# Pairing the narrow score tiles of two attention branches in one PSUM bank

## The chip, the cores and the metric

The kernel runs on the eight cores of one Trainium2 chip. Each core takes two of the sixteen sequences and does the whole layer for them; no data passes between cores. The metric is the device time in microseconds of the slowest core, as the median of several runs. The profile shows one execution on the core that took longest in it.

## The reference

One decoder layer on x of 16 x 2048 x 1024: a norm, one input projection, two mixers side by side (native sparse attention with 8 heads of 64 in 2 groups, and a gated delta rule with 4 heads of 128), an output projection, then a SwiGLU block with 2816 hidden columns and a final norm. The change touches two of the three branches of the sparse attention:

```python
s = einsum('bcghd,bngkd->bghck', q, k) * (64 ** -0.5)   # scores of the branch's keys
p = softmax(where(mask, s, -1e30))                       # selected: causal and in the 8 chosen blocks of 64 keys
o = einsum('bghck,bgckd->bcghd', p, v)                   # window: 0 <= t - kpos < 512
o_nsa = gate0 * o_cmp + gate1 * o_slc + gate2 * o_win
```

The third branch (compressed) scores 127 pooled keys; its weights give the importance from which the 8 blocks are chosen.

## The kernel before, in words

A core goes through stages, each closed by a barrier of all engines: norm, projections, a convolution stage, the **mixers** stage, output projection with the second norm, and the feed-forward stage; then the same for its second sequence. Only the mixers stage is touched.

In it, `mixers` (line 903) interleaves three generators on every engine: the attention (`pe_attn`, `act_attn`, `dve_attn`, `pool_attn`), the part of the delta rule that prepares a tile of 128 tokens (`pe_pre` ...) and the part that carries the state through it (`pe_scan` ...). A period of 11 slots (`NSLOT`) handles one tile of 128 tokens, and there are 17 periods, so 187 slots. Each half slot first takes one step of the delta rule and then `SHARE[half]` score tiles. `SHARE` (lines 892 to 900) deals the tiles out by weight, 128 a block of 128 query columns plus 120 a tile, so that they end nine slots before the last. The order on each engine is therefore written out by the program, and an engine that waits holds up all that stands behind it on its queue.

The attention works on query chunks c of 512 columns (four blocks of 128) and two groups g; one pair (c, g) is a plan k = 2c + g. A score tile of a head is 128 keys (partitions) by up to 512 queries. `nsa_plan` (line 65) lists them: for the selected branch (br 1) all key tiles up to the chunk's last, for the window branch (br 2) those from four before the chunk's first. With dq = key tile - 4c, a tile with dq > 0 lies on the causal edge and holds only blocks dq to 3; a window tile with dq < 0 holds only blocks 0 to dq + 4. So some tiles have 384, 256 or 128 columns. Each has a bank for itself.

What happens to tile n: TensorE multiplies keys and queries into one of the three score banks (line 943), adds the causal or the window mask with one more matmul of 128 columns (lines 945 to 948), ScalarE takes the exponential into one of five `s_PT` buffers (line 994), and three tiles later (`LAG`) TensorE multiplies each block of it with the values into one of two output banks (lines 957 to 960). It waits for the exponential of tile n - 3 before it writes the score bank (line 934), and for VectorE's reading of the output bank before a branch's first value matmul (line 956). When a branch of a head ends, VectorE divides by the row sum, applies the gate (lines 1010 to 1044) and GpSimd adds it up (`s_onsa`).

`nsa_schedule` (line 93) sets the order: the plan of k, with the four compressed tiles of k + 1 put in at positions 0, 4, 8 and 12; the squares for the norm at positions 6, 8, 10, 12, the normalisation (`rms`, `s_onbf`) at 14, the top-8 (`top`, lines 1045 to 1055) of k + 1 at 15, the transposes of the normalised output (`tp`, lines 972 to 981) at 24 and 28, and, at position `half`, the transposes of the selection (`sel`, line 970) that VectorE copies into the queries (line 1060). The transposes take an output bank too. The counts of positions are in tiles.

In the profile, helpers stand for their callers: L395 is any matmul, L398 any ScalarE activation, L401 and L405 VectorE's and GpSimd's.

Of the kernel before, what the change touches and what calls it, by code (L numbers as in the profile page):

```python
# [64 lines left out]
def nsa_plan(c, g):  # L65

    lanes = []  # L70
    for items in ([(h, br) for h in range(4) for br in (1, 2)],):
        lane = []
        for h, br in items:
            kts = list(range(0, 4 * c + 4)) if br == 1 else list(range(max(0, 4 * c - 4), 4 * c + 4))
            for n, kt in enumerate(kts):
                dq = kt - 4 * c
                lane.append((h, br, kt, dq, max(0, dq), 3 if br == 1 else min(3, dq + 4), n == 0, n == len(kts) - 1))
        lanes.append(lane)
    out = []
    for n in range(max(len(x) for x in lanes)):  # L80
        for lane in lanes:
            if n < len(lane):
                out.append(lane[n])
    return out


# [2 lines left out]
NPT = LAG + 2  # L89
# [3 lines left out]
def nsa_schedule():  # L93

    steps, late, free, of = [], [], [(b, None) for b in range(NOB)], {}  # L100

    def values(n, c, g, item):
        key = ("out", c, 4 * g + item[0], item[1])
        before = None
        if item[6]:
            of[key], before = free.pop(0)
        steps.append(("pv", n, c, g, item, of[key], before))
        if item[7]:
            steps.append(("out", c, g, item[0], item[1], of[key]))
            free.append((of[key], key))  # L110

    def passing(*key):
        bank, before = free.pop(0)
        steps.append(key + (bank, before))
        free.append((bank, key))

    n = 0
    for k in range(-1, 8):
        tiles = [(k + 1, (h, 0, 0, 0, 0, 3, True, True)) for h in range(4)] if k < 7 else []
        plan = [(k, item) for item in nsa_plan(k // 2, k % 2)] if k >= 0 else []  # L120
        half = len(tiles) + len(plan) // 2
        if plan:
            for h, tile in enumerate(tiles):
                plan.insert(4 * h, tile)
        else:
            plan = tiles
        for m, (k_, item) in enumerate(plan):
            steps.append(("st", n, k_ // 2, k_ % 2, item))
            late.append((n, k_ // 2, k_ % 2, item))
            n += 1  # L130
            if len(late) > LAG:
                values(*late.pop(0))
            if k >= 0 and m == half and k < 7:
                passing("sel", k + 1)
            if k > 0 and k % 2 == 0 and m in (6, 8, 10, 12):
                steps.append(("sq", k // 2 - 1, m // 2 - 3))
            if k > 0 and k % 2 == 0 and m == 14:
                steps.append(("rms", k // 2 - 1))
            if k > 0 and k % 2 == 0 and m in (24, 28):
                passing("tp", k // 2 - 1, (m - 24) // 4)  # L140
            if k >= 0 and m == 12 + LAG and k < 7:
                steps.append(("top", k + 1))
        if k == -1:
            while late:
                values(*late.pop(0))
            steps.append(("top", 0))
            passing("sel", 0)
    while late:
        values(*late.pop(0))
    steps += [("sq", 3, tq) for tq in range(4)] + [("rms", 3)]  # L150
    passing("tp", 3, 0)
    passing("tp", 3, 1)
    return steps, n


def build_program(tables, learning):
# [240 lines left out]
    def act(e, out, in_, func, **kw):  # L397
        return e.activation(out=out, in_=in_, func=func, **kw)  # L398
# [490 lines left out]
        return RECB[n % NREC]  # L889


    cols = [(step[4][5] - step[4][4] + 1) * 128 + 120 for step in SCHED if step[0] == "st"]
    SHARE, done, upto = [], 0, 0
    for half in range(2 * NSLOT * (NT + 1)):
        upto = min(sum(cols), sum(cols) * (half + 1) / (2 * (NSLOT * (NT + 1) - 9)))
# [27 lines left out]
    def pe_attn(e, s):  # L923
        for at, step in enumerate(SCHED):
            if step[0] == "st":
                if at:
                    yield
                _, n, c, g, item = step
                h, br, kt, dq, lo, hi, first, last = item
                hh = 4 * g + h  # L930
                c0, c1 = lo * 128, (hi + 1) * 128
                st = ps[STB[n % NST]]
                if n >= NST:
                    a_act.wait_ge(e, ("exp", s, n - NST))
                if br == 0:
                    mm(e, st[:], kcT[g][0:96, :], QK[0:96, hh, c * 512:(c + 1) * 512], True, False)
                    m_ = mm(e, st[:], ident, cmpmask[:, c * 512:(c + 1) * 512], False, True)
                else:
                    if br == 1:
                        a_dve.wait_ge(e, ("sel", s, 2 * c + g))  # L940
                    diag = dq >= 0
                    edge = br == 2 and dq + 4 <= 3
                    m_ = mm(e, st[:, c0:c1], QK[0:96, 6 + 2 * br + g, kt * 128:(kt + 1) * 128], QK[0:96, hh, c * 512 + c0:c * 512 + c1],
                            True, not (diag or edge))
                    if diag:
                        m_ = mm(e, st[:, dq * 128:(dq + 1) * 128], ident, causal, False, True)
                    if edge:
                        m_ = mm(e, st[:, (dq + 4) * 128:(dq + 5) * 128], ident, anti, False, True)
                m_.then_inc(*a_pe.up(("st", s, n)))
            elif step[0] == "pv":  # L950
                _, n, c, g, item, ob, before = step
                h, br, kt, dq, lo, hi, first, last = item
                width = 65 if br else 97
                a_act.wait_ge(e, ("exp", s, n))
                if before:
                    a_dve.wait_ge(e, before_event(s, before))
                for tq in range(lo, hi + 1):
                    rhs = Vtok[:, kt, (br - 1) * 2 + g, :] if br else vca[g][:]
                    m_ = mm(e, ps[OUTB[ob]][:, tq * width:(tq + 1) * width], PT[n % NPT][:, tq * 128:(tq + 1) * 128], rhs,
                            first and tq == lo, last and tq == hi, True)  # L960
                m_.then_inc(*a_pe.up(("pv", s, n)))
                if last:
                    a_pe.at["out", s, c, 4 * g + h, br] = a_pe.n
            elif step[0] == "sel":
                _, k, ob, before = step
                a_dve.wait_ge(e, ("selb", s, k))
                if before:
                    a_dve.wait_ge(e, before_event(s, before))
                for tq in range(4):
                    t = e.transpose(psb[OUTB[ob]][0:96, tq * 128:(tq + 1) * 128], selb[:, tq, :], ident)  # L970
                t.then_inc(*a_pe.up(("selT", s, k)))
            elif step[0] == "tp":
                _, c, half, ob, before = step
                a_dve.wait_ge(e, ("onbf", s, c))
                if before:
                    a_dve.wait_ge(e, before_event(s, before))
                for tq in range(2):
                    for k in range(4):
                        t = e.transpose(psb[OUTB[ob]][:, (tq * 4 + k) * 128:(tq * 4 + k + 1) * 128],
                                        onbf[:, 2 * half + tq, k * 128:(k + 1) * 128], ident)  # L980
                t.then_inc(*a_pe.up(("tp", s, c, half)))
        yield

    def act_attn(e, s):
        for at, step in enumerate(SCHED):
            if step[0] == "st":
                if at:
                    yield
                _, n, c, g, item = step
                c0, c1 = item[4] * 128, (item[5] + 1) * 128  # L990
                a_pe.wait_ge(e, ("st", s, n))
                if n >= NPT:
                    a_pe.wait_ge(e, ("pv", s, n - NPT))
                act(e, PT[n % NPT][:, c0:c1], ps[STB[n % NST]][:, c0:c1], AF.Exp, scale=0.125).then_inc(*a_act.up(("exp", s, n)))
            elif step[0] == "sq":
                _, c, tq = step
                a_pool.wait_ge(e, ("sum", s, c))
                a_dve.wait_ge(e, ("cmpout", s, c))
                if c:
                    a_dve.wait_ge(e, ("onbf", s, c - 1))  # L1000
                a_act.wait_ge(e)
                act(e, junk2[:], onsa[c % 2][:, tq, :], AF.Square, accum_out=fst[:, tq:tq + 1]).then_inc(*a_act.up(("sq", s, c)))
        yield
# [789 lines left out]
```

## Time and profile before

| | us |
|---|---|
| runs of the kernel, median (lowest to highest) | 2835.78 (2835.41 to 2838.67) |
| the profiled execution, own time | 2834.88 |
| its span on the slowest core | 2833.4 |
| mixers stage, first sequence | about 348 to 880 |
| mixers stage, second sequence | about 1750 to 2283 |

The own time holds 1.5 us more than the span, and the median of the runs lies 0.9 us above it. The cores' spans are 2818.8 to 2833.4 us. A stage is read best by its stretch of time: the page's shares are means over stages that differ. In the views a wait is put down to the engine that came last.

### The profile page before, as it was taken

To read this page: it belongs to the slowest core of one execution; us is meant where nothing else is said; L and a number is where in the kernel's file an instruction comes from. 1 tells how busy PE (TensorE), PEld (TensorE's weight loads), DVE (VectorE), ACT (ScalarE), POOL (GpSimd) and SP (SyncE) were. 2 spreads that over 40 slices of the span, in tenths; PEclk is the share of its full clock that TensorE was granted. 3 is DMA by queue.
4 is the path that set the end of the run, shared out by engine and by line. 5 is a ranking of instruction groups with operands and counts; after the bars stand their busy time and mean duration, and the time that the engine had idled before them with its cause. 6 is when DMAs were issued, how large, how long until landed. Compare 5 with 4: busy or idle time off the path is not lost.

```text
span 2833.4 us, 53104 instructions; the slowest of 8 cores (2818.8 to 2833.4 us)
## 1 busy us (share of the span) xinstructions
PE 2314.1 (82%) x17716; PEld 1308.7 (46%) x17716; DVE 1438.0 (51%) x2825; ACT 1325.6 (47%) x2751; POOL 627.4 (22%) x879
## 2 busy tenths in 40 slices
PE   1887867777786999999929877676887779999997
PEld 1543345555563444444415333555665544444443
DVE  3558577777764422211254584777777553222122
ACT  3558546777783211111245683566787722112111
POOL 0201124443441121011002011343344411210100
PEclk9989978989997999999959898898999989999999
DMA  8001100000005775353280020000000076743522
GB/s 199 19 8 24 16 5 6 6 6 6 6 10 144 184 114 93 117 77 53 97 199 1 12 27 8 5 5 6 6 6 9 6 214 136 115 99 103 78 53 90
DMA packets 65689, 167.53 MB, mean 59 GB/s; under 512 B 8976, under 2 KB 9104, under 8 KB 64656
## 3 DMA queue, kind: packets, MB, share of 16 engines
q0 software_dynamic: 40176, 77.85, 18.4%
q1 hardware_dynamic: 25248, 86.27, 9.2%
q8 instruction: 151, 2.47, 0.4%
q14 instruction: 114, 0.93, 0.1%
HBM read 208.37 MB, written 33.55 MB: 85 GB/s over the span
## 4 chain that ended last, share of the span: by engine, by line
PE 61%; DVE 15%; issue 9%; ACT 6%; DMA 5%; POOL 3%; DVEq 1%; ACTq 0%; SPq 0%; POOLq 0%
PE ps L395 59%; DMA s_xt<-x 3%; DVE s_gacc L409 2%; DMA s_oxt<-x 2%; DVE s_gM L401 1%; DVE s_sm L401 1%; ACT s_PT L398 1%; DVE s_gSbf L401 1%; DVE s_Sst L401 1%; DVEq L59 1%; ACT s_gq L398 1%; ACT s_gxbuf L398 1%; ACT s_gacc L398 1%; ACT s_junk L398 1%; DVE s_impsum L401 1%
## 5 line engine op out<-in xcount | busy, mean ns | idle before, releaser
L398 ACT ACTIVATE s_PT<-ps 128x512 bf16<-128x512 f32 (+3 forms) x1152 | 519.3, 503 | 217.8 <-PE ps L395 211.3
L395 PE MATMUL ps<-s_hT,s_fwgu 128*128 128x512 bf16 x2816 | 613.0, 381 | 4.3 <-DVE s_hT L401 4.3
L395 PEld LDWEIGHTS ps<-s_hT,s_fwgu 128*128 128x128 bf16 x2816 | 276.5, 98 | 339.9 <-issue 10.9
L395 PE MATMUL ps<-s_QK 96*128 96x512 bf16 (+3 forms) x1088 | 365.9, 348 | 27.4 <-ACT s_PT L398 25.6
L401 DVE TENSOR_TENSOR s_factT<-ps,s_fsgt 128x512 bf16<-128x512 f32 x176 | 121.7, 692 | 487.3 <-PE ps L395 486.2
L398 ACT ACTIVATE s_fsgt<-ps 128x512 bf16<-128x512 f32 x176 | 105.2, 597 | 485.6 <-PE ps L395 485.5
L395 PE MATMUL ps<-s_fwd,s_factT 128*128 128x512 bf16 x1408 | 304.5, 379 | 0.0
L395 PE MATMUL ps<-s_Vtok,s_PT 128*128 128x65 bf16 x3296 | 285.3, 198 | 22.1 <-DVE s_onsa L401 14.0
L395 PEld LDWEIGHTS ps<-s_Vtok,s_PT 128*128 128x128 bf16 x3296 | 220.0, 101 | 125.0 <-issue 52.8
L395 PE MATMUL ps<-s_hT,s_gwb 128*128 128x512 bf16 x1024 | 242.4, 385 | 5.9 <-DVE s_nbeta L405 5.9
L409 DVE SCALAR_TENSOR_TENSOR s_gacc<-s_gxbuf,s_convw,s_gacc 128x512 f32<-128x512 f32 x288 | 213.2, 750 | 45.1 <-ACT s_gacc L398 24.7
L1400 POOL DMA_DIRECT2D s_fwgu<-wg x88 | 47.0, 534 | 761.9 <-PE ps L395 757.6
L395 PEld LDWEIGHTS ps<-s_fwd,s_factT 128*128 128x128 bf16 x1408 | 137.7, 98 | 166.2
L401 POOL TENSOR_TENSOR s_onsa<-s_onsa,s_tmpo 128x256 f32<-128x256 f32 x128 | 92.5, 723 | 439.8 <-DVE s_tmpo L401 439.8
L395 PE MATMUL ps<-s_cbf 128*128 128x128 bf16 (+1 forms) x768 | 188.3, 247 | 0.0
L398 ACT ACTIVATE s_fjunk<-s_fx3t 128x1024 bf16<-128x1024 f32 x32 | 33.8, 1057 | 254.9 <-DVE s_fx3t L401 254.9
L395 PEld LDWEIGHTS ps<-s_hT,s_gwb 128*128 128x128 bf16 x1024 | 95.3, 99 | 109.2 <-issue 14.1
L395 PEld LDWEIGHTS ps<-s_QK 96*128 96x128 bf16 x1088 | 110.6, 102 | 50.5 <-issue 39.1
L522 PE MATMUL ps<-s_cbf,s_hn 128*128 128x128 bf16 x256 | 32.4, 307 | 119.2 <-DVE s_hn L405 119.2
L401 DVE TENSOR_TENSOR s_fx3t<-ps,s_fx2t 128x512 f32<-128x512 f32 x64 | 44.2, 691 | 158.2 <-PE ps L395 158.2
L395 PE MATMUL ps<-s_wqk,s_hT 128*128 128x512 bf16 x512 | 119.1, 387 | 3.7 <-DVE s_gng L405 1.9
L401 DVE TENSOR_TENSOR s_gM<-ps,s_gM 128x512 bf16<-128x512 f32 x160 | 109.8, 686 | 14.9 <-PE ps L395 11.1
(219 smaller groups left out, 3734.0 us busy)
## 6 DMA issues: line engine op xcount, KB each, us to landing
s_fwgu<-wg POOLq DMA_DIRECT2D x88, 256.0 KB, 4.2
s_fwgu<-wu POOLq DMA_DIRECT2D x88, 256.0 KB, 5.2
s_xt<-x SPq DMA_DIRECT2D x32, 512.0 KB, 7.7
s_oxt<-x SPq DMA_DIRECT2D x32, 512.0 KB, 10.4
x2s<-s_ox2t SPq DMA_DIRECT2D x32, 512.0 KB, 7.7
s_fx2t<-x2s SPq DMA_DIRECT2D x32, 512.0 KB, 4.1
out<-s_fx3t SPq DMA_DIRECT2D x32, 512.0 KB, 2.9
s_fwd<-wd POOLq DMA_DIRECT2D x44, 256.0 KB, 6.3
```

The costliest lines, as they stand in the source:

```text
L59: e.wait_ge(self.sem, v)
L395: return e.matmul(out, lhsT, rhs, start=start, stop=stop, skip_group_check=skip)
L398: return e.activation(out=out, in_=in_, func=func, **kw)
L401: return e.tensor_tensor(out=out, in0=in0, in1=in1, op=op)
L409: return e.scalar_tensor_tensor(out=out, in0=in0, scalar=scalar, in1=in1, op0=op0, op1=op1)
L522: t = e.transpose(psb[6 + i % 2][:, k * 128:(k + 1) * 128], n_hn[i % 2][:, k * 128:(k + 1) * 128], ident)
L1400: e.dma_start(out=wgu[rg][:], in_=wg_d[u % NFC]).then_inc(*wgu_in[rg].up((s, u), 16))
```

## The change

The plan now gives tiles of several *pieces*. A piece is what a tile was: one key tile with its blocks lo to hi; its columns start at block `at` of the bank. Full tiles stay alone. Selected branch: the pieces dq = 1 (384 columns) and dq = 3 (128) share a tile, dq = 2 (256) is one. Window branch after the first chunk: -1, 0, then 1 with -4, -2 with 3 and -3 with 2, five tiles in place of eight; in the first chunk 0, then 1 with 3, then 2. The window branch's keys are no longer taken in ascending order. All tiles start at column 0 of their bank, one exponential covers all pieces, and every piece keeps its own score, mask and value matmuls. The position `half` of the selection transposes gets a floor of 21. The weight of a tile in `SHARE` goes by its blocks as before.

```diff
+    def piece(br, dq, at):
+        return (4 * c + dq, dq, max(0, dq), 3 if br == 1 else min(3, dq + 4), at)
+
     out = []
+    for h in range(4):
+        for br in (1, 2):
+            if br == 1:
+                tiles = [[dq] for dq in range(-4 * c, 1)] + [[1, 3], [2]]
+            elif c:
+                tiles = [[-1], [0], [1, -4], [-2, 3], [-3, 2]]
+            else:
+                tiles = [[0], [1, 3], [2]]
+            for n, dqs in enumerate(tiles):
+                pieces, at = [], 0
+                for dq in dqs:
+                    pieces.append(piece(br, dq, at))
+                    at += pieces[-1][3] - pieces[-1][2] + 1
+                out.append((h, br, pieces, at, n == 0, n == len(tiles) - 1))
...
-        half = len(tiles) + len(plan) // 2
+        half = max(len(tiles) + len(plan) // 2, 21)
...
-    cols = [(step[4][5] - step[4][4] + 1) * 128 + 120 for step in SCHED if step[0] == "st"]
+    cols = [step[4][3] * 128 + 120 for step in SCHED if step[0] == "st"]
...
+                    for kt, dq, lo, hi, at_ in pieces:
+                        diag = dq >= 0
+                        edge = br == 2 and dq + 4 <= 3
+                        m_ = mm(e, st[:, at_ * 128:(at_ + hi - lo + 1) * 128], QK[0:96, 6 + 2 * br + g, kt * 128:(kt + 1) * 128],
+                                QK[0:96, hh, c * 512 + lo * 128:c * 512 + (hi + 1) * 128], True, not (diag or edge))
+                        if diag:
+                            q_ = at_ + dq - lo
+                            m_ = mm(e, st[:, q_ * 128:(q_ + 1) * 128], ident, causal, False, True)
+                        if edge:
+                            q_ = at_ + dq + 4 - lo
+                            m_ = mm(e, st[:, q_ * 128:(q_ + 1) * 128], ident, anti, False, True)
...
+                for kt, dq, lo, hi, at_ in pieces:
                     rhs = Vtok[:, kt, (br - 1) * 2 + g, :] if br else vca[g][:]
+                    for tq in range(lo, hi + 1):
+                        q_ = at_ + tq - lo
+                        done_ += 1
+                        m_ = mm(e, ps[OUTB[ob]][:, tq * width:(tq + 1) * width], PT[n % NPT][:, q_ * 128:(q_ + 1) * 128], rhs,
+                                first and done_ == 1, last and done_ == ntq, True)
...
-                act(e, PT[n % NPT][:, c0:c1], ps[STB[n % NST]][:, c0:c1], AF.Exp, scale=0.125).then_inc(*a_act.up(("exp", s, n)))
+                act(e, PT[n % NPT][:, 0:c1], ps[STB[n % NST]][:, 0:c1], AF.Exp, scale=0.125).then_inc(*a_act.up(("exp", s, n)))
```

## Rows read from the trace of the kernel before

**Rows 1.** Page, head and section 1: busy time, share of the span, instructions

```profile
span 2833.4 us, 53104 instructions; the slowest of 8 cores (2818.8 to 2833.4 us)
...
PE 2314.1 (82%) x17716; PEld 1308.7 (46%) x17716; DVE 1438.0 (51%) x2825; ACT 1325.6 (47%) x2751; POOL 627.4 (22%) x879
```

**Rows 2.** Windows: length, PE, PEld, DVE, ACT, POOL busy (x), clock, DMA

```profile
348.00:880.40 532.40, 391.59 (x4928) 292.32 (x4928) 372.35 (x836) 354.81 (x784) 212.98 (x242) 0.88 0.04 6
1750.00:2283.00 533.00, 389.26 (x4928) 291.80 (x4928) 371.79 (x838) 355.21 (x784) 213.11 (x242) 0.88 0.04 6
348.00:414.00 66.00, 42.83 (x459) 30.79 (x459) 44.21 (x142) 32.77 (x74) 19.45 (x23) 0.79 0.03 5
455.20:465.50 10.30, 6.43 (x47) 4.35 (x48) 8.03 (x21) 3.32 (x6) 0.61 (x1) 0.50 0.01 2
```

**Rows 3.** Waits of PE, 348 to 880 us: total us, times, longest

```profile
PE ps L395 <- ACT s_PT L398: 14.4, 34, 1.3
...
PE ps L395 <- DVE s_onsa L401: 10.0, 9, 2.7
...
PE ps L970 <- DVE s_selb L406: 6.4, 1, 6.4
...
PE ps L970 <- DVE s_tmpo L401: 4.6, 1, 4.6
```

**Rows 4.** Chain of waits, 348 to 880 us, shares by line

```profile
by line: PE ps L395 37.9%; issue 16.3%; DVE s_gM L401 3.6%; DVE s_sm L401 2.6%; DVE s_gSbf L401 2.3%; DVE s_Sst L401 2.3%; ACT s_PT L398 2.0%; DVE s_impsum L401 1.7%; DVE s_onbf L401 1.6%; POOL s_gEA L401 1.6%; DVEq L59 1.5%; DVE s_gosb L40
```

**Rows 5.** Groups by shape, 348 to 880 us: busy, mean ns, idle before

```profile
L398 ACT ACTIVATE s_PT<-ps 128x512 bf16<-128x512 f32 x312 | 175.0, 598 | 71.8 <-PE ps L395 70.1
...
L398 ACT ACTIVATE s_PT<-ps 128x384 bf16<-128x384 f32 x88 | 43.4, 494 | 17.5 <-PE ps L395 17.5
...
L398 ACT ACTIVATE s_PT<-ps 128x256 bf16<-128x256 f32 x88 | 34.4, 391 | 10.2 <-PE ps L395 9.8
...
L395 PE MATMUL ps<-s_QK 96*128 96x384 bf16 x88 | 30.8, 350 | 0.5 <-ACT s_PT L398 0.4
...
L395 PE MATMUL ps<-s_QK 96*128 96x256 bf16 x88 | 25.5, 289 | 2.9 <-ACT s_PT L398 2.5
L398 ACT ACTIVATE s_PT<-ps 128x128 bf16<-128x128 f32 x88 | 24.4, 288 | 9.5 <-PE ps L395 8.6
...
L395 PE MATMUL ps<-s_QK 96*128 96x128 bf16 x88 | 20.0, 228 | 4.6 <-ACT s_PT L398 4.3
```

**Rows 6.** Timeline of ACT: start, us, instructions run together (first's shape)

```profile
390.47 0.94 ACT L398 ACTIVATE s_PT<-ps 128x384 bf16<-128x384 f32 x3 [0.42 <-PE ps L395]
391.63 0.60 ACT L398 ACTIVATE s_PT<-ps 128x512 bf16<-128x512 f32 x1 [0.23 <-PE ps L395]
...
538.43 0.70 ACT L398 ACTIVATE s_PT<-ps 128x256 bf16<-128x256 f32 x3
```

**Rows 7.** Timeline of PE and DVE at four stalls, with idle before

```profile
384.87 0.17 DVE L1020 RECIPROCAL s_sm<-ps 128x4 f32<-128x4 f32 x1
...
385.42 0.42 DVE L401 TENSOR_TENSOR s_tmpo<-ps,s_sm 128x256 f32<-128x256 f32 x1
...
385.99 0.63 PE L970 MATMUL ps<-s_cbf,s_selb 128*96 128x128 bf16 x4 [4.61 <-DVE s_tmpo L401]
...
386.73 1.22 DVE L1060 COPY s_QK<-ps 32x2048 bf16<-32x2048 bf16 x1 [0.89 <-PE ps L970]
...
406.81 0.28 PE L395 MATMUL ps<-s_Vtok,s_PT 128*128 128x65 bf16 x4 [2.72 <-DVE s_onsa L401]
...
450.22 3.06 DVE L401 TENSOR_TENSOR s_onbf<-s_onsa,s_fst 128x2048 bf16<-128x2048 f32 x1 [1.99 <-POOL s_fst L401]
...
457.77 0.24 DVE L406 TENSOR_SCALAR s_selb<-s_impsum,s_m 128x32 bf16<-128x32 f32 x1
...
458.75 0.48 PE L395 MATMUL ps<-s_gX,s_gY 128*128 128x128 bf16 x3 [7.55 <-DVE s_gY L1221]
...
511.96 0.33 PE L395 MATMUL ps<-s_vca,s_PT 128*128 128x97 bf16 x4 [2.35 <-DVE s_tmpo L401]
```

More of the change, by code:

```diff
@@ L65, in nsa_plan @@
 def nsa_plan(c, g):
[L70 to L78, printed above, removed]
-    out = []
[L80 to L83, printed above, removed]
+    def piece(br, dq, at):
+        return (4 * c + dq, dq, max(0, dq), 3 if br == 1 else min(3, dq + 4), at)
+    out = []
+    for h in range(4):
[12 more added lines that the diff above has]
+                out.append((h, br, pieces, at, n == 0, n == len(tiles) - 1))
     return out
@@ L104, in values @@
         before = None
-        if item[6]:
+        if item[4]:
             of[key], before = free.pop(0)
         steps.append(("pv", n, c, g, item, of[key], before))
-        if item[7]:
+        if item[5]:
             steps.append(("out", c, g, item[0], item[1], of[key]))
@@ L118, in nsa_schedule @@
     for k in range(-1, 8):
-        tiles = [(k + 1, (h, 0, 0, 0, 0, 3, True, True)) for h in range(4)] if k < 7 else []
+        tiles = [(k + 1, (h, 0, [(0, 0, 0, 3, 0)], 4, True, True)) for h in range(4)] if k < 7 else []
         plan = [(k, item) for item in nsa_plan(k // 2, k % 2)] if k >= 0 else []
-        half = len(tiles) + len(plan) // 2
+        half = max(len(tiles) + len(plan) // 2, 21)
         if plan:
@@ L928, in pe_attn @@
                 _, n, c, g, item = step
-                h, br, kt, dq, lo, hi, first, last = item
+                h, br, pieces, ntq, first, last = item
                 hh = 4 * g + h
-                c0, c1 = lo * 128, (hi + 1) * 128
                 st = ps[STB[n % NST]]
@@ L940, in pe_attn @@
                         a_dve.wait_ge(e, ("sel", s, 2 * c + g))
[L941 to L948, printed above, removed]
+                    for kt, dq, lo, hi, at_ in pieces:
[9 more added lines that the diff above has]
+                            m_ = mm(e, st[:, q_ * 128:(q_ + 1) * 128], ident, anti, False, True)
                 m_.then_inc(*a_pe.up(("st", s, n)))
@@ L951, in pe_attn @@
                 _, n, c, g, item, ob, before = step
-                h, br, kt, dq, lo, hi, first, last = item
+                h, br, pieces, ntq, first, last = item
                 width = 65 if br else 97
@@ L956, in pe_attn @@
                     a_dve.wait_ge(e, before_event(s, before))
-                for tq in range(lo, hi + 1):
+                done_ = 0
+                for kt, dq, lo, hi, at_ in pieces:
                     rhs = Vtok[:, kt, (br - 1) * 2 + g, :] if br else vca[g][:]
-                    m_ = mm(e, ps[OUTB[ob]][:, tq * width:(tq + 1) * width], PT[n % NPT][:, tq * 128:(tq + 1) * 128], rhs,
-                            first and tq == lo, last and tq == hi, True)
+                    for tq in range(lo, hi + 1):
[3 more added lines that the diff above has]
+                                first and done_ == 1, last and done_ == ntq, True)
                 m_.then_inc(*a_pe.up(("pv", s, n)))
@@ L989, in act_attn @@
                 _, n, c, g, item = step
-                c0, c1 = item[4] * 128, (item[5] + 1) * 128
+                c1 = item[3] * 128
                 a_pe.wait_ge(e, ("st", s, n))
```

## The prediction, made before the kernel was run

> **What bounds the kernel now.** I read the page first, then the stages, then one stage by waits, by chain and by shape. The page [rows 1] gives TensorE 82% of the span, a mean over stages that have nothing in common. The change touches only the mixers stage, in which attention tiles are dealt out between the steps of the delta rule. It stands twice in the trace, from 348 to 880 us and from 1750 to 2283 us [rows 2]: 532 + 533 = 1065 of 2833 us. In it no engine is full: TensorE is busy 391.6 of 532.4 us, VectorE 372.4, ScalarE 354.8. So what bounds it is order: five queues, each in order, that hold each other up. The chain of the stage says by whom [rows 4]: TensorE work leads with 37.9%, hand-over time ("issue") has 16.3%, then come many VectorE entries, and the exponentials (s_PT) have 2.0%, some 10.6 us. What TensorE waited for [rows 3]: 14.4 us for exponentials, 10.0 for VectorE's reading of an output bank (s_onsa), 6.4 and 4.6 us at the selection transposes. The first 66 us are the loosest: TensorE 42.8 and clock 0.79 [rows 2]. The clock has its two levels, 1.2 and 2.4 GHz; after the longest stalls it stands at the lower one, as from 455.2 to 465.5 us (0.50) [rows 2], behind a TensorE that had stood idle for 7.55 us [rows 7].
>
> **The change part by part.** Per sequence and stage.
>
> **1. Fewer exponentials.** The shapes of before are 312 of 512 columns, 88 each of 384, 256 and 128 [rows 5]: 576, not 584, and 1776 blocks of 128 columns. After it there are 424 of 512 and 40 of 256: 464 tiles, 424*4 + 40*2 = 1776 blocks, so 112 fewer and not a column less. The price of one instruction looks like its duration without its columns: 288, 391, 494 and 598 ns [rows 5] rise by 103 ns a block, which leaves 185 ns; 112 * 185 = 20.7 us. I do not take that. ScalarE's instructions overlap: the run of 384, 256 and 128 columns took 0.94 us and the run of 256, 128 and 128 took 0.70 us [rows 6] (a row names the first's shape; the others follow from the order of the tiles), where the durations add to 1.17 and 0.97. The second run holds 512 columns, and one exponential of 512 took 0.60 [rows 6]: two instructions cost 0.10 us, 50 ns each. So ScalarE gets back 112 * 0.05 = 5.6 us, or up to 20.7 where the pieces never stood back to back. The Trainium skill, page "ScalarE: Activation LUTs", section "What ACT_TABLE_LOAD costs", has 186 ns of fixed cost for an ACTIVATE with immediates and an overlap of about 93 ns back to back; by it the relief would be 112 * 93 ns = 10.4 us, an estimate. The trace agrees with the fixed part (185) and leaves a smaller rest (50), and the measurement decides.
>
> None of that is on the path by itself, since ScalarE is idle for a third of the stage. What can come back is TensorE's wait for it. Score tiles have three banks, so a score matmul waits for the exponential three tiles back. With narrow tiles three tiles are little work and the wait shows: 0.5 us before the 384-column score matmuls, 2.9 before those of 256, 4.6 before those of 128, in which exponentials have 0.4 + 2.5 + 4.3 = 7.2 of the 14.4 us [rows 5, 3]. With 512 columns three tiles are three or four times as long. Bounds: 0 (the wait only becomes one for VectorE) to 7.2 us; I take **4.5**, a little above the middle, since half of the idle time stood at tiles that vanish.
>
> **2. TensorE's own work.** Scores, mask matmuls and value matmuls are the same in number and width: 0. There are 112 waits for a bank and 112 for an exponential fewer; the page shows no busy time for them, and I cost them at 0 (upper bound: they are part of the 7.2).
>
> **3. Selection in the first chunk.** Between the top-8 step (tile 15 of a plan) and the transposes that wait for it lay 5 tiles with 14 blocks; with the floor of 21 there are 6 tiles with 20 blocks. The transposes of the second plan waited 4.61 us [rows 7, 3], and the last thing VectorE did before them was the 0.97 us of an output chain (384.87 to 385.84) [rows 7]. Six more blocks and one more recurrence slot lie ahead of them now. Bounds 0 to 4.6; I take **3**, as the same VectorE work remains but starts earlier against TensorE. The 6.38 us of the very first selection stay, as it has only compressed tiles ahead of it.
>
> **4. The other fixed positions.** Squares (6 to 12), the normalisation (14), the top-8 (15) and the transposes (24, 28) are counted in tiles, and tiles grow. From tile 12 to 15 of the third plan the widths were 512, 256, 384, 512; now all four are 512. There sits the longest stall, 7.55 us [rows 7]. VectorE's burst, from the normalisation at 450.22 us to the last step of the top-8 at 457.77 [rows 7], is as long as before, so of the stall only the part for which VectorE itself waited can shrink: bounds 0 to 2; I take **1**.
>
> **5. Output banks.** There are two, and a branch's first value matmul waits until VectorE has read the bank. I followed the schedule function for both and counted the tiles between the release and the reuse. Four reuses with a single one-block tile between disappear; of this kind I take the waits of 2.72 and 2.35 us [rows 7], so up to 5 us return for the four, some 4 likely. But three reuses with nothing between appear: in both plans of the first chunk, where the third head's selected branch ends right before the transposes and its window branch follows, and in the third plan, where selection and output transposes now fall on the same tile (28) and the same bank. Price: an output chain of 0.97 us twice and VectorE's copy of 1.22 us [rows 7] with its queue, 3.2 to 5 us. Behind the waiting matmul stand all later score tiles and recurrence steps on TensorE's queue, so ScalarE would starve too. Together -4 to +5; I take **0**.
>
> **6. Where the recurrence steps fall.** Tiles are dealt by weight, 128 a block plus 120 a tile, over 356 half slots. The weight falls from 296448 to 283008, so a half slot gets 795 in place of 833. Of the half slots 34 had three tiles and 170 one; now none has three and 248 have one. End and start are where they were, half slot 355. SP and POOL get no new instruction, and no DMA is moved past another; the output weights' loads hang on the recurrence. 0, with a likely small gain that I leave to the range.
>
> **Sum.** 4.5 + 3 + 1 + 0 = 8.5 us a stage, 17 us for two. Against the profiled execution (span 2833.4, own time 2834.9) that is 2817.9; the median of the runs is 0.9 us above it, so 2818.8: I say **2819 us**, 0.6% faster.
>
> **The rivals.**
> *A. The stalls take the clock with them (faster by 1.3%).* All upper bounds come true, 7.2 + 4.6 + 2 + 4 = 17.8 a stage, 36 us for two; and stretches at 1.2 GHz vanish, where 6.4 us of TensorE work in 10.3 us [rows 2] would be 3.2. One such stretch less a stage makes 2 * 2 us more after overlap: 2796. For it: mean clock 0.88, so a quarter of the stage runs at half. Against: the long stalls are VectorE's bursts, and they stay. The Trainium skill, page "TensorE: Matmul & The Clock Gate", section "HAM oscillation — how this bites in real kernels", describes idle time between groups of matmuls that throws the clock back; the row agrees.
> *B. VectorE takes it all (no change, 2834).* VectorE has 372 us to do in any case, and the chain leads through its s_gM, s_sm, s_gSbf and s_Sst [rows 4]. If TensorE only comes sooner to a recurrence step whose input is late, all three terms turn into waits for VectorE. For it: exponentials are 2.0% of the chain. Against: the narrow tiles' waits are recorded as waits for ScalarE alone.
> *C. The bank reuses bite (slower, 2845).* Nothing of 1, 3 and 4 comes, and the three reuses with nothing between cost the full 5 us in each stage, as they stand where clock and cover are worst: +10 us, so 2845. It decides from the point where a new wait of TensorE for s_tmpo or s_QK (L1060) at the transposes is longer than what the exponential waits gave back. For it: VectorE was the last engine in nearly every long wait [rows 3, 7]. Against: reuses as tight as four blocks or less fall from 33 to 24 in all.
> *D. The change does not do what it says.* The counts above come from the schedule itself (576, not 584, to 464), so only the size of the claim is off; no chance of its own.
>
> **The numbers.** A measurement of this kernel can tell about 0.2% (5.7 us) from no change. Forecast 0.50, A 0.18, B 0.18, C 0.14. Hence faster 0.68, same 0.18, slower 0.14. The range leaves out the end of A and most of what is beyond C: 2797 to 2842.
>
> **What would show it.** Right: exponentials 424 + 40 a stage; ScalarE busy down by about 6 us, not 21; TensorE's wait for s_PT from 14.4 to under 8; the wait at the second selection under 2 us; stages of about 524 us each. VectorE's busy time of 372 stays. Rival B shows as the same stage length, with less waiting for s_PT and more for s_gM or s_Sst; rival C as waits of 1 to 3 us at L970 and L979 after 370 and 440 us; rival A as a mean clock above 0.90. The forecast is wrong if the stages do not shrink alike, or if ScalarE's relief is near 21 us and the stage follows it.

## The result, and the profile after

The changed kernel took 2860.3 us (median of ten runs, against 2839.4 for the kernel before on the same chips). The ratio is **1.0066** (1.0047 to 1.0084): slower by 0.7%, where 0.6% faster was forecast and 2842 was the upper end. Runs in which the cores of a whole die were slowed are left out of every ratio, interval and count of runs or cores in this document. Seven of the ten are left; the profiled execution is the fastest of them, 2838.96 us with a span of 2837.4, and the other six took 2855 to 2863. The two stages on the slowest core of the profile, then on the fastest, with the columns of [rows 2] and, last of each, the stretch from 140 to 180 us of the second stage:

```profile
348.40:877.70 529.30, 382.23 (x4928) 287.50 (x4928) 375.05 (x836) 344.29 (x672) 212.19 (x242) 0.89 0.04 6
1747.70:2288.30 540.60, 396.86 (x4928) 298.32 (x4928) 376.22 (x836) 346.64 (x672) 212.13 (x242) 0.86 0.04 6
1888.00:1928.00 40.00, 29.41 (x344) 21.89 (x341) 30.78 (x73) 23.85 (x45) 15.07 (x18) 0.83 0.05 8
```

```profile
344.70:876.70 532.00, 384.53 (x4928) 289.18 (x4928) 375.85 (x836) 344.59 (x672) 211.76 (x242) 0.88 0.04 6
1740.40:2271.90 531.50, 385.20 (x4929) 289.81 (x4930) 375.76 (x836) 344.98 (x672) 211.86 (x242) 0.89 0.04 6
1880.70:1920.70 40.00, 27.80 (x365) 20.88 (x363) 32.50 (x75) 24.08 (x47) 14.35 (x16) 0.91 0.06 8
```

Two things stand there. With the better clock a stage lasts 529 to 532.5 us over the cores, against 532.4 and 533 before [rows 2]: far from the 8.5 us forecast. And the same instructions last 540.6 us on a core whose granted clock was 0.86; in this execution seven of the eight cores have a second stage of 537 to 541 us. Over the seven runs 16 of 56 core records have a mean clock under 0.919, with a mean span of 2854 us; in the 67 runs of the kernel before that stand beside the experiments, on four chips, 4 of 536 do. A run counts its slowest core, and in six of the seven runs that is one of the 16.

ScalarE gave back 10.5 us in the first stage (354.8 to 344.3) and 8.6 in the second of the slowest core (355.2 to 346.6). TensorE's waits in the first stage, in total, times and longest:

```profile
PE ps L400 <- DVE s_gM L406: 21.3, 29, 3.4
PE ps L400 <- DVE s_Sst L406: 20.7, 27, 5.4
PE ps L400 <- DVE s_gosb L406: 18.0, 12, 9.0
...
PE ps L400 <- ACT s_PT L403: 6.9, 21, 1.1
...
PE ps L400 <- DVE s_tmpo L406: 6.4, 9, 1.3
PE ps L981 <- DVE s_selb L411: 6.4, 1, 6.4
PE ps L400 <- DVE s_onsa L406: 4.2, 4, 2.3
```

The wait for exponentials halved, 14.4 to 6.9 us [rows 3]. The three waits for the recurrence (s_gM, s_Sst, s_gosb) now hold 60.0 us; before they held 37.8:

```profile
PE ps L395 <- DVE s_Sst L401: 14.1, 20, 2.2
PE ps L395 <- DVE s_gM L401: 14.1, 19, 3.5
...
PE ps L395 <- DVE s_gosb L401: 9.6, 9, 4.8
```

The shapes show the counts and where the narrow tiles' waits went:

```profile
L403 ACT ACTIVATE s_PT<-ps 128x512 bf16<-128x512 f32 x424 | 236.4, 598 | 101.7 <-PE ps L400 99.8
...
L400 PE MATMUL ps<-s_QK 96*128 96x256 bf16 x88 | 23.5, 295 | 0.5 <-ACT s_PT L403 0.2
...
L400 PE MATMUL ps<-s_QK 96*128 96x128 bf16 x88 | 20.1, 229 | 0.0
...
L403 ACT ACTIVATE s_PT<-ps 128x256 bf16<-128x256 f32 x40 | 15.5, 387 | 8.1 <-PE ps L400 7.7
```

Before a 128-column score matmul TensorE stood 4.6 us in all, now 0.0. ScalarE's own idle time before its exponentials did not change: 101.7 + 8.1 = 109.8 us, against 109.0 for the four groups of [rows 5]. The longest stall in the middle of the stage grew, from the 7.55 us of [rows 7], and so did a later one, from 3.51 us (at 518.37 us before, for s_gM) to 5.27:

```profile
461.83 0.37 PE L400 MATMUL ps<-s_gM,s_gX 128*128 128x128 bf16 x2 [9.01 <-DVE s_gosb L406]
...
521.09 0.27 PE L400 MATMUL ps<-s_gvb,s_gM 128*128 128x128 bf16 x1 [5.27 <-DVE s_zT L414]
```

VectorE in the first of the two: the normalisation, the last step of the top-8, and behind it the recurrence step that TensorE waited for.

```profile
453.93 2.29 DVE L406 TENSOR_TENSOR s_onbf<-s_onsa,s_fst 128x2048 bf16<-128x2048 f32 x1 [2.23 <-POOL s_fst L406]
...
460.72 0.24 DVE L411 TENSOR_SCALAR s_selb<-s_impsum,s_m 128x32 bf16<-128x32 f32 x1
460.99 0.69 DVE L406 TENSOR_TENSOR s_gosb<-ps,s_eg_all 64x512 f32<-64x512 f32 x1
```

In the chain of the first stage TensorE's share fell from 37.9% [rows 4] to 30.9%, hand-over rose from 16.3 to 18.1, s_gM from 3.6 to 4.3:

```profile
by line: PE ps L400 30.9%; issue 18.1%; DVE s_gM L406 4.3%; DVE s_sm L406 3.8%; DVE s_gSbf L406 2.6%; DVE s_Sst L406 2.5%; DVE s_gY L1232 2.4%; DVE s_impsum L406 1.9%; DVE s_gosb L406 1.6%; DVEq L59 1.6%; DVE s_tmpo L406 1.6%; POOL s_gEA L4
```

My theory at this point: VectorE's order bounds the stage (the forecast's rival B), and more time at the low clock, behind longer stalls, makes it slower. Rivals: the new dealing of the recurrence steps; the output banks; ScalarE after all.

### The profile page after: what moved, and what is told of

Its sections match the earlier page's. It is cut to its first block, busy times and chain, and to the rows that moved or that the text cites. A ratio compares the mean times of both kernels' runs of the same rounds, so it can differ in the third digit from the quotient of the medians.

```text
span 2837.4 us, 52432 instructions; the slowest of 8 cores (2816.6 to 2837.4 us)
## 1 busy us (share of the span) xinstructions
PE 2315.7 (82%) x17716; PEld 1311.5 (46%) x17716; DVE 1445.4 (51%) x2825; ACT 1307.1 (46%) x2527; POOL 626.0 (22%) x879
## 4 chain that ended last, share of the span: by engine, by line
PE 60%; DVE 17%; issue 9%; ACT 5%; DMA 3%; POOL 3%; DVEq 1%; ACTq 0%; SPq 0%; POOLq 0%
PE ps L400 58%; DMA s_xt<-x 2%; DVE s_gacc L414 2%; DVE s_gM L406 2%; DVE s_sm L406 1%; DVE s_gSbf L406 1%; DVE s_gY L1232 1%; DVE s_Sst L406 1%; DVEq L59 1%; ACT s_gxbuf L403 1%; DVE s_impsum L406 1%; ACT s_gq L403 1%; ACT s_gacc L403 1%; DMA s_oxt<-x 1%; POOL s_gEA L406 1%
## 5 line engine op out<-in xcount | busy, mean ns | idle before, releaser
L403 ACT ACTIVATE s_PT<-ps 128x512 bf16<-128x512 f32 (+1 forms) x928 | 496.1, 580 | 224.2 <-PE ps L400 219.3
L400 PE MATMUL ps<-s_QK 96*128 96x512 bf16 (+3 forms) x1088 | 357.2, 354 | 13.5 <-ACT s_PT L403 12.0
L400 PE MATMUL ps<-s_Vtok,s_PT 128*128 128x65 bf16 x3296 | 252.5, 199 | 20.1 <-DVE s_tmpo L406 11.2
L400 PEld LDWEIGHTS ps<-s_Vtok,s_PT 128*128 128x128 bf16 x3296 | 206.2, 102 | 117.5 <-issue 51.7
L400 PE MATMUL ps<-s_cbf 128*128 128x128 bf16 (+1 forms) x768 | 171.6, 249 | 0.0
L400 PEld LDWEIGHTS ps<-s_hT,s_gwb 128*128 128x128 bf16 x1024 | 95.6, 99 | 109.4 <-issue 14.4
L400 PE MATMUL ps<-s_gM,s_gX 128*128 128x128 bf16 x640 | 66.8, 231 | 77.4 <-DVE s_Sst L406 29.3
```

The lines of the kernel that those rows point to most:

```text
L400: return e.matmul(out, lhsT, rhs, start=start, stop=stop, skip_group_check=skip)
```

## The experiments

Every ratio is to the kernel before, run beside it on the same chip, with its 95% interval. The runs stood in four groups, each on a chip of its own: the first four experiments, the next four, the next four, the last three. So it is ratios that are set beside each other across groups, not times.

**The weight of a tile by its pieces.** The changed kernel deals tiles out by 128 a block and 120 a tile, so a pair weighs less than its two tiles did. This gives that back:

```diff
-    cols = [step[4][3] * 128 + 120 for step in SCHED if step[0] == "st"]
+    cols = [step[4][3] * 128 + 120 * len(step[4][2]) for step in SCHED if step[0] == "st"]
```

> The changed kernel with the weight of a tile counted by pieces (128 a block plus 120 a piece), so that the recurrence steps fall beside the same blocks as in the kernel before; tiles and exponentials stay paired. Theory 1 (VectorE's order bounds the stage, and the clock falls more often behind TensorE's stalls): the dealing is not the cause, so the stages keep 530 to 541 us and the ratio to the kernel before stays at 1.003 to 1.008. Rival (the new dealing of the recurrence steps is what costs): the stages return to 532 on all cores and the ratio to 0.998 to 1.002.

**0.9963** (0.9950 to 0.9977), median 2826.5. My theory said the dealing is not the cause, and fell: one line that moves at most two of the 464 tiles past any recurrence step takes 1.0% off the changed kernel, and makes it faster than the one before. The rival had the direction; its range ended at 0.998, so the pairs, with the floor of 21, do bring something at this dealing. The profiled core's stages:

```profile
346.00:878.40 532.40, 385.50 (x4911) 292.24 (x4928) 374.06 (x836) 345.81 (x672) 212.88 (x242) 0.87 0.04 6
1746.20:2274.70 528.50, 381.84 (x4911) 289.67 (x4928) 372.94 (x836) 344.99 (x672) 212.90 (x242) 0.89 0.04 6
```

VectorE and ScalarE are as busy as in the changed kernel, and the stages last 527 to 533 us over all cores.

**Only the window branch paired**, the selected branch single:

```diff
-                tiles = [[dq] for dq in range(-4 * c, 1)] + [[1, 3], [2]]
+                tiles = [[dq] for dq in range(-4 * c, 1)] + [[1], [2], [3]]
```

> Only the window branch is paired; the selected branch keeps its narrow tiles (496 tiles a sequence). Theory 1: waits of TensorE for exponentials of 8 to 12 us a stage, the difference again as waits for VectorE, stages of 530 to 541 us, ratio 1.000 to 1.007. Rival (each pairing costs by its count, through the banks): a ratio of about 1.005, 80 of 112 parts of the whole, with more waits for s_tmpo and s_onsa than before (over 16 us a stage).

1.0005 (0.9985 to 1.0026), with stages of 533 to 541 us. The rival's 1.005 lies outside the interval. Theory 1's range reaches into it, but this kernel has a dealing of its own as well, so it tells little about either.

**The normalisation away from the top-8 step:**

```diff
-            if k > 0 and k % 2 == 0 and m == 14:
+            if k > 0 and k % 2 == 0 and m == 19:
```

> The changed kernel with the normalisation (s_onbf) at position 19 in place of 14, so that it no longer stands right ahead of the top-8 step on VectorE's queue. Theory 1: the stall of 9.0 us near 461 us shrinks to 5 us or less and the ones near 584 and 727 by 1 to 2 us, less time at the low clock, stages of 522 to 528 us, total 0.3 to 0.8% below the changed kernel and at or below the kernel before. Rival (VectorE's total load bounds the stage, wherever the burst stands): the stall only splits in two, stages of 530 to 541 us, ratio to the kernel before above 1.002.

1.0031 (1.0012 to 1.0050); stages of 534 to 542 us. The stall did shrink, from 9.01 to 4.67 us:

```profile
456.80 0.58 PE L400 MATMUL ps<-s_gM,s_gX 128*128 128x128 bf16 x4 [4.67 <-DVE s_gosb L406]
...
465.94 0.61 PE L990 MATMUL ps<-s_cbf,s_onbf 128*128 128x128 bf16 x8 [1.41 <-DVE s_onbf L406]
```

But the stages did not follow. The total is 0.3% below the changed kernel's, the least that theory 1 named, with intervals that just meet, and it stays above the kernel before. The numbers lie in the rival's ranges, but its reason does not hold: the run with the weight by pieces has the same VectorE work, 374 us, in stages of 527 to 533 us. That the moved burst costs elsewhere is likely and not shown.

**ScalarE relieved by force**, in the kernel before (work left out; the buffers are set to one at the stage's start). The edit halves every full exponential and, unlike what the expectation says, leaves the narrow ones whole, since none is wider than 384 columns:

```diff
+                c1 = min(c1, c0 + 384) if c1 - c0 < 512 else c0 + 256
```

> The kernel before with half of every full exponential and the last block of the wider narrow ones left out (their weights are then stale values or ones), which takes some 65 us of a stage off ScalarE, about twelve times what the change gives back. Theory 1 (ScalarE is not on the path): stages of 524 to 533 us, total within 0.6% of the kernel before; waits of TensorE for exponentials fall to under 5 us and those for VectorE rise. Rival (the forecast's first term, ScalarE's relief comes back as time): stages of 515 us or less, total at least 1.2% below.

0.9985 (0.9974 to 0.9996), and the stages are nearly what they were:

```profile
348.20:880.40 532.20, 395.46 (x4928) 295.25 (x4929) 371.48 (x836) 298.54 (x784) 215.72 (x247) 0.87 0.04 6
1747.80:2279.90 532.10, 393.49 (x4928) 293.81 (x4928) 369.42 (x836) 297.93 (x784) 215.77 (x247) 0.87 0.04 6
```

ScalarE is busy 56 us less in a stage (298.5 against 354.8) and the stages are 0.2 and 0.9 us shorter. TensorE's wait for exponentials fell from 14.4 to 6.3 us, over the 5 expected, and further than the change brought it.

```profile
PE ps L395 <- ACT s_PT L398: 6.3, 14, 1.0
```

So at this dealing neither ScalarE's load nor 8 us of TensorE's waiting for it comes back as time. The run does not say what fewer tiles bring: it still has 576, and 3.4 of the 6.3 us stand before the score matmuls of 256 and 128 columns.

**The changed kernel's dealing, without its pairs**: the kernel before with 60 less on each tile that would be in a pair.

```diff
+    cols = [(step[4][5] - step[4][4] + 1) * 128 + 120 - 60 * ((step[4][3] in (1, 3)) + (step[4][1] == 2 and step[4][3] < -1) + (step[4][1] == 2 and step[2] > 0 and step[4][3] == 2))
+            for step in SCHED if step[0] == "st"]
```

> The kernel before, its 576 tiles unpaired, but with 60 taken off the weight of each tile that the change pairs, so that the recurrence steps fall beside the same blocks as in the changed kernel. Theory 2 (the dealing is what made the change slower, not the pairing): ratio to the kernel before of 1.003 to 1.010, with more low clock in a stage (over 130 us on most cores). Rival (dealing matters only together with pairs): 0.998 to 1.002.

**1.0052** (1.0018 to 1.0086), as theory 2 said: stages of 537 to 542 us, with TensorE's waits for s_gM at 22.8 and s_gosb at 15.1 us, as in the changed kernel. At every half slot this kernel stands within three blocks of where the changed one stands. It has neither pairs nor the floor of 21, so the loss is the dealing's, with pairs or without.

```profile
PE ps L395 <- DVE s_gM L401: 22.8, 27, 4.8
PE ps L395 <- DVE s_onsa L401: 15.3, 10, 4.5
PE ps L395 <- DVE s_gosb L401: 15.1, 14, 4.4
```

**Other weights, with pairs.** 240 a piece, and blocks alone:

```diff
-    cols = [step[4][3] * 128 + 120 for step in SCHED if step[0] == "st"]
+    cols = [step[4][3] * 128 + 240 * len(step[4][2]) for step in SCHED if step[0] == "st"]
```

> The changed kernel with 240 a piece in the weight in place of 120 a tile. Theory 2a (a trend: pieces were given too few recurrence steps, since each costs its own matmuls and mask): below the run with 120 a piece, 0.992 to 0.996. Theory 2b (no trend, only where VectorE's burst meets the recurrence steps): anywhere from 0.996 to 1.008.

> The changed kernel with blocks alone in the weight, the other end of the row 240, 120 a piece, 120 a tile, 0. Theory 2a (trend): slower than the changed kernel, 1.008 to 1.015. Theory 2b (meeting place): anywhere from 0.996 to 1.010, not in order.

240 a piece: **0.9898** (0.9862 to 0.9934), median 2810.3. Its stages:

```profile
346.70:869.60 522.90, 385.40 (x4928) 290.99 (x4928) 374.71 (x836) 345.40 (x672) 213.68 (x242) 0.88 0.04 6
1738.90:2258.90 520.00, 382.35 (x4929) 287.90 (x4930) 375.08 (x836) 345.18 (x672) 213.72 (x242) 0.90 0.04 6
```

Blocks alone: 1.0003 (0.9975 to 1.0031), which is better than 120 a tile. So it is no plain trend: 2a fell at this end, and at the other the gain was larger than it said.

The waits that grew in the changed kernel are nearly as long in this fast one, 56.4 us against 60.0:

```profile
PE ps L400 <- DVE s_Sst L406: 24.7, 23, 5.4
PE ps L400 <- DVE s_gM L406: 17.6, 25, 3.5
PE ps L400 <- DVE s_gosb L406: 14.1, 14, 2.3
```

With 120 a piece they sum to 50.2 and in the unpaired kernel with the changed dealing to 51.2. They do not rank the kernels by time, so they do not explain the loss by themselves.

**The floor of 21 taken away**, at 120 a piece:

```diff
-        half = max(len(tiles) + len(plan) // 2, 21)
+        half = len(tiles) + len(plan) // 2
```

> The run with 120 a piece, without the floor of 21 for the selection transposes (they go to position 16 in the first chunk). The forecast's third term: the floor is worth 3 us a stage, so this run is 0.2% above the one with 120 a piece, and TensorE waits over 3 us before the transposes of the second plan. Rival: VectorE hides it, within 0.1%.

0.9980 (0.9947 to 1.0013), against 0.9963 with it. The waits at the transposes for s_selb went from 6.4 us in one to 15.8 us in three, so the floor does take a wait away; in the total the intervals overlap, and the 0.2% is not shown.

**Weights again, and pairs again.** 240 a tile in the kernel before; 400 a piece; 120 a piece and 400 for a branch's last tile; 240 a piece with the normalisation at 19.

```diff
+    cols = [(step[4][5] - step[4][4] + 1) * 128 + 240 for step in SCHED if step[0] == "st"]
...
+    cols = [step[4][3] * 128 + 120 * len(step[4][2]) + 400 * step[4][5] for step in SCHED if step[0] == "st"]
```

> The kernel before, unpaired, with 240 a tile in the weight: the dealing of the run with 240 a piece, without its pairs. If the dealing alone makes that run fast: ratio 0.990 to 0.995. If the pairs carry it: 0.996 to 1.003. The difference between this run and the one with 240 a piece is what pairing is worth with the dealing held; between 120 a piece and the kernel before it was 0.4%, so I expect 0.2 to 0.5% again.

> The changed kernel with 400 a piece. Theory 2a (trend: more recurrence steps beside narrow pieces is better until something else is late): 0.986 to 0.990. Theory 2b (meeting place of bursts and steps): back to 0.992 to 1.004.

> The changed kernel with 120 a piece and 400 more for the last tile of each branch, whose end costs VectorE about 1 us. If the early, VectorE-bound chunk is where too little else ran (the mechanism behind the trend): 0.985 to 0.992, with the first 66 us less idle. If not: 0.994 to 1.005.

> The run with 240 a piece, with the normalisation at position 19 in place of 14. At the changed kernel's dealing this was worth about 0.3%, by medians more. If the two add: 0.984 to 0.988. If it only moved the meeting place: 0.989 to 0.996.

The four in order: 1.0004 (0.9994 to 1.0013), 0.9925 (0.9910 to 0.9940), 1.0004 (0.9989 to 1.0019), 0.9917 (0.9903 to 0.9930). Unpaired, the better dealing is worth nothing, and pairing is worth 1.1% there, where 0.2 to 0.5 was expected; 400 a piece is no better than 240, so the trend of 2a ends there too; the guess that the early chunk wants more recurrence steps fell; and moving the burst, which helped a little before, does not add. Dealing and pairs (with the floor of 21) set beside each other:

| dealing | unpaired | paired |
|---|---|---|
| as in the changed kernel (120 a tile) | 1.0052 | 1.0066 |
| 120 a piece | 1 (the kernel before) | 0.9963 |
| 240 a piece | 1.0004 | 0.9898 |

**Does the clock carry the loss?** Matmuls that do nothing, in the place where TensorE stalls:

```diff
+                if n in (76, 180, 316):
+                    for _ in range(20):
+                        mm(e, st[:], ident, cmpmask[:, 0:512], True, True)
```

> The changed kernel with 20 more matmuls of 512 columns (4.3 us at the high clock, results overwritten) in each of three places of a stage, right where TensorE stalls behind VectorE's burst (tiles 76, 180 and 316, the ones after the top-8 step of the third, fifth and seventh plan). If the clock is what costs: the stall near 461 us shrinks from 9.0 to about 5 us without the stage getting longer, less low clock, all cores at 0.92 or more, ratio 0.996 to 1.002. If the stalls as such cost: the matmuls only fill idle time, ratio stays at 1.004 to 1.008; and if they delay the steps behind them, 1.010 or more.

> The same matmuls in the run with 240 a piece, where the stall near 462 us is 5.4 us and the clock is better. If the clock costs there too: 0.984 to 0.989. If they mostly delay: 0.990 to 0.998.

> 240 a piece, the window branch paired, the selected branch not. If the window's pairs (80 of the 112) carry the gain: 0.990 to 0.994. If both are needed, as the selected branch's narrow end meets the next branch's first tiles: 0.995 to 1.001.

In the changed kernel: **1.0014** (1.0002 to 1.0025), so with 60 such matmuls a stage the ratio is 0.5% lower. None of its 48 core records has a clock under 0.919, and its runs took 2841 to 2844 us. The stall is shorter by what fills it, 4.67 us in place of 9.01:

```profile
459.40 0.48 PE L400 MATMUL ps<-s_gM,s_gX 128*128 128x128 bf16 x3 [4.67 <-DVE s_gosb L406]
```

In its profiled execution the stages last 532.8 and 540.6 us, so it does not beat the changed kernel's best execution; executions of 2855 us and more are missing. Whether the matmuls took them away is not settled: the changed kernel without them was not run beside it, and on this chip the kernel before has none of its 128 core records under 0.919 either. With 240 a piece: 0.9889 (0.9874 to 0.9904), the fastest of all, but within the interval of the run without them, although the mean clock of the cores rose from 0.928 to 0.932 up to 0.936 to 0.938. Window pairs alone at 240: 0.9951 (0.9938 to 0.9964), at the edge of the range for "both are needed": about half of the gain, and both branches' pairs for the rest.

## Why the prediction was wrong, by its own steps

**1, fewer exponentials.** The count was right (424 + 40), and so was the wait, under 8 us. Two things were not. The relief of ScalarE was sized at 5.6 us and measured 10.5 in the first stage: 94 ns for each of the 112 that went. Not all pieces stood back to back: in the trace of before 149 of the 528 narrow exponentials of both stages started only after ScalarE had run idle. The Trainium skill, page "ScalarE: Activation LUTs", section "What ACT_TABLE_LOAD costs", came nearer with its overlap (10.4, an estimate by it); two runs of instructions in my rows were too few to price the rest. And the 4.5 us taken as time did not come in the changed kernel, whose stages with the better clock are at most some 3 us shorter; in the kernel before, half of every full exponential left out took 8 us off the wait and 0.2 us off the stage. That is rival B's picture. With the dealing held, though, the terms 1 to 5 together brought 0.4% (0.9963), some 10 us of the 17 forecast, so B is not the whole account, and which of the terms brought them is not shown.

**3, the second selection.** TensorE's wait behind an output bank there went from 4.61 us to 0.8, under the 2 foretold; no time is shown for it.

**4, the fixed positions.** I gave this 1 us. The stall grew from 7.55 to 9.01 us: TensorE had run out of work 1.1 us before VectorE's burst began, where before it worked 1.0 us into it, and then stood behind s_gosb, which VectorE reaches only after all of the top-8 (460.99 us in the lines above).

**5, the output banks.** Taken as 0. TensorE's waits for a bank (s_onsa, s_tmpo, the copy into s_QK, at value matmuls and transposes) sum to some 16 us against 21 before; the third plan's clash cost 1.47 us. Rival C is refuted as a mechanism, although the time lies on its side.

**6, the dealing, is the step that failed.** It stood at "0, with a likely small gain". I counted how many half slots have one, two or three tiles, and took evenness for a gain; I did not ask how far the attention moves against the recurrence. By the two kernels' own weights it runs up to 8 blocks ahead of where it stood, 5 on average in the middle of the stage. With pairs held, the new weight costs the difference of 1.0066 and 0.9963, some 29 us of 2838, and without pairs 1.0052 shows nearly the whole loss. It is also the one step whose price no row of before could bound, and my range took in nothing for a loss by it.

**The clock.** Rival A had stretches of low clock vanish; they multiplied instead, in one of every three or four core records. They also stand in other experiments (normalisation moved: 8 of 72; this dealing unpaired: 4 of 48; blocks alone: 9 of 88; 120 a piece without the floor: 8 of 80), so not only where the dealing is the bad one. They go with the difference between about 2840 and 2858 us; that they cause it is argued from the spans and from the filler, beside which the changed kernel itself was not run. The gain at 240 a piece is not the clock's: its first stage takes 522.9 us at 0.88, the one before 532.4 at 0.88. And 120 a piece with 400 for a branch's last tile has core clocks of 0.929 to 0.934, against 0.926 to 0.929 before, and gains nothing. That one core enters this state and another does not, with the same instructions in one execution, the two cores' windows at the top show; what decides it stays open.

**What stays open.** Why pairs bring 1.1% at 240 a piece, 0.4% at 120 a piece and nothing at 120 a tile. I tried three explanations (more steps beside narrow pieces, more steps in the early chunk, the burst alone), and each missed at least one run. Why this dealing costs what it does is open as well. The meeting of VectorE's bursts with the recurrence steps is seen in one stall of 9.01 us; moving the burst halved that stall and left the stages long, and the waits for the recurrence are nearly as long in the fastest kernels.

## What to carry to other kernels

Where several in-order queues are woven together by a planner, a change of tile sizes is first a change of the planner's weights: hold the dealing fixed (here, weigh a pair as its pieces) when you judge the change, and then sweep the weight by itself. Before you price the relief of an engine, take that engine's work out by force once; if 56 us less leaves the stage as it is, do not price the change by that engine's relief. And look at every core of every run: the median of the changed kernel lies 21 us above its profiled execution.

## What was not expected of the hardware

With sixty matmuls of 512 columns a stage whose results are thrown away, the changed kernel came out faster, 1.0014 in place of 1.0066. The Trainium skill, page "TensorE: Matmul & The Clock Gate", section "HAM oscillation — how this bites in real kernels", describes how idle time between groups of matmuls throws the clock back; these runs fit it, with 16 of 56 core records under a mean clock of 0.919 without the filler and 0 of 48 with it, but the two were not run beside each other, so the filler's part is not shown. And the state differs between cores that run the same instructions in the same execution: second stages of 531.5 and 540.6 us, at 0.89 and 0.86.
